# Two groups of 512 tokens with seven block products for the gate and up tiles on cores 4 to 7, groups of 264 and 256 on cores 0 to 3

### What does this kernel compute?

```python
x <- LN1(alpha*x + 0.5*SwiGLU_1(x))     # D = 1024, F = 2816: gate, up = x @ w_up; silu(gate)*up @ w_down
u = x ; h = u @ w_in                    # q | k | v | conv_in | gates
z = q.k / sqrt(d) + b_sb[h]             # 16 heads of 64
A[t,s] = sigmoid(z[t,s]) * prod_{s<j<t} (1 - sigmoid(z[t,j]))     # strictly causal
B = pointwise(swish(LN(depthwise_conv31(GLU(conv_in)))))
x <- LN2(alpha*x + (sigmoid(g_a)*(A@w_proj_a) + sigmoid(g_b)*B) @ w_out)
x <- LN3(alpha*x + 0.5*SwiGLU_2(x))
```

### What was edited?

Cores 4 to 7 get a program of their own, `late_program`, in a memory plan of its own. Cores 0 to 3 keep the old functions with a near group of 264 tokens and a far group of 256. In `late_program` both groups have 512 tokens. A gate tile and an up tile (2 x 128 features), the two halves of the 1024 input channels and the two halves of 512 tokens are taken as a product of 2 by 2 blocks: seven block products of 128 x 512 by 512 x 256 in place of eight. GpSimd makes four sums of weight blocks for each pair of tiles, VectorE and GpSimd make four sums of token blocks once per group, and VectorE puts the products together from PSUM. The own projections are plain float32 products and stand after the feed-forward blocks. The attention takes the 1024 keys of a head at once.

```diff
-NEAR = 2
+NEAR = 1
-FAR = NB - NEAR - 1
+FAR = 2
-CH = TB // 2
+CH = TB
+GROUP = 512
+HALF_TILE = D // 2
+SPAN = GROUP // 2
+            def sum_weights(pool, J):
+                s2, a11, a12, a21, a22, s1, s4 = (raw_unit(J, pos) for pos in range(7))
...
+                pool.tensor_tensor(s1, a21, a22, ALU.add).then_inc(L["w_sum"], 1)
+                pool.tensor_tensor(s2, s1, a11, ALU.subtract).then_inc(L["w_sum"], 1)
+                pool.tensor_tensor(a21, a11, a21, ALU.subtract).then_inc(L["w_sum"], 1)
+                pool.tensor_tensor(s4, a12, s2, ALU.subtract).then_inc(L["w_sum"], 1)
+            def up_pe(pe, J):
+                t, j = divmod(J, FT)
+                for p in range(7):
...
+                    elif p == 4:
+                        pe.wait_ge(L["comb"], 5 * J + 1)
...
+                    pe.wait_ge(L["w_low"], 7 * J + p + 1)
+                    for kb in range(4):
...
+                        for k, (w, x) in enumerate(((high_unit, xop_high), (high_unit, xop_low), (low_unit, xop_high))):
+                            mm = pe.matmul(product_region(J, p), w(J, UNIT_OF[p])[:, rows], x[:, p, kb, :],
+                                           start=(p in (0, 2, 3) and kb == 0 and k == 0), stop=(kb == 3 and k == 2), skip_group_check=True)
+            def down_pe(pe, G):
+                pe.wait_ge(L["d_low"], 2 * G + 2)
+                pe.wait_ge(L["hid_lo"], FT * t + 2 * g + 2)
+                for d in range(KB):
+                    if KB * G + d >= 2:
+                        pe.wait_ge(L["acc"], KB * G + d - 1)
...
+                            mm = pe.matmul(ps[:, 6 + d % 2, :], w[:, k, d * P:(d + 1) * P], x[:, hid_slot(FT * t + 2 * g + k), :],
+            def group_up_dve(dve, J, follower):
+                low_some(dve, follower, (0,))
+                combine(dve, J, 0)
+                low_some(dve, follower, (1,))
+                combine(dve, J, 1)
+                low_some(dve, follower, (2,))
+                combine(dve, J, 2)
+                low_some(dve, follower, (3, 4))
+                combine(dve, J, 3)
+                hidden(dve, J, 0)
+                combine(dve, J, 4)
+                low_some(dve, follower, (5, 6))
+                hidden(dve, J, 1)
+                hidden_low(dve, J)
+            def forward_pe(pe):
+                for t in range(2):
+                    up_pe(pe, FT * t)
+                    for g in range(FG):
+                        up_pe(pe, FT * t + 2 * g + 1)
+                        if 2 * g + 2 < FT:
+                            up_pe(pe, FT * t + 2 * g + 2)
+                        down_pe(pe, G)
...
+            def forward_dve(dve):
...
+                        group_up_dve(dve, J, J + 1 if J + 1 < 2 * FT else None)
+                        if 2 * g + 2 < FT:
+                            group_up_dve(dve, J + 1, None)
+                            for d, some in enumerate(((0, 1), (), (2,), (), (3,), (), (4,), ())):
+                                low_some(dve, J + 2, some)
+                                add_down(dve, G, d)
+                            low_some(dve, J + 2, (5, 6))
+                        elif t == 0:
+                            for c in range(2):
+                                tokens_dve(dve, 1, c)
+                            for d in range(KB):
+                                if d < 7:
+                                    for c in range(2):
+                                        tokens_low(dve, 1, d, c)
+                                add_down(dve, G, d)
...
+            def own_job(pe, name, i):
+                w = place(LATE_PLACE[name, i])
+                for kb in range(KB):
+                    mm = pe.matmul(ps[:, job_bank(n), 0:GROUP - lo], w[:, kb * P:(kb + 1) * P], acc1[:, kb, lo:GROUP],
+                                   start=(kb == 0), stop=(kb == KB - 1))
...
-        first, serving = role(NEW, NB // 2 - 1 - NEAR)
-        _, prompt = role(0, FAR)
+        first, serving = role(NEW, FAR)
+        prompt = late_program()
```

More of the change, by code:

```diff
@@ L116 @@
 LATE = (("k", 2), ("v", 0), ("k", 3), ("k", 4), ("v", 1), ("k", 5), ("k", 6), ("k", 7), ("v", 2), ("v", 3))
-STEPS = [(what, m, part) for what, m in LATE for part in range(2 if what == "k" else FAR)]
+STEPS = [(what, m, part) for what, m in LATE for part in range(2 if what == "k" else V_PARTS)]
 SCORE_AT = (0, 3, 7, 10, 14, 18, 21, 25)
@@ L262, in job_places, with late_tiles @@
         {job: job_kept(jobs[n - 4], new) if n >= 4 else None for n, job in enumerate(jobs)}
+HALF_TILE = D // 2
+SPAN = GROUP // 2
+WINDOW = HIST + P
+UNIT_OF = (1, 0, 3, 5, 2, 4, 6)
+def late_tiles():
+    tiles = []
+    for i in range(KB):
+        tiles += [(name, i) for name in OWNS] + ([("k1", i - 2)] if i >= 2 else [])
+    tiles += [("k1", KB - 2), ("k1", KB - 1)]
+    places = {tile: n % 8 for n, tile in enumerate(tiles)}
+    for m in range(KB):
+        tiles.append(("v1", m))
+        places["v1", m] = 3 + m % 5
+    for name, m, r in (("k2", 0, 6), ("v2", 0, 7), ("v2", 1, 3), ("k2", 1, 4), ("v2", 2, 5), ("k2", 2, 6), ("v2", 3, 4), ("k2", 3, 6),
+                       ("v2", 4, 7), ("v2", 5, 3), ("k2", 4, 6), ("k2", 5, 6), ("v2", 6, 5), ("v2", 7, 4), ("k2", 6, 6), ("k2", 7, 6)):
+        tiles.append((name, m))
+        places[name, m] = r
+    return tiles, places
@@ new lines, with late_jobs @@
+LATE_TILES, LATE_PLACE = late_tiles()
+PARTED = [("k1", m) for m in range(KB)] + [("v1", m) for m in range(KB)] + [
+    ("k2", 0), ("v2", 0), ("v2", 1), ("k2", 1), ("k2", 2), ("v2", 2), ("v2", 3), ("k2", 3), ("k2", 4), ("v2", 4), ("v2", 5),
+    ("k2", 5), ("k2", 6), ("v2", 6), ("v2", 7), ("k2", 7)]
+SHELF_NAME = {"k1": "k", "k2": "k", "v1": "v", "v2": "v"}
+def late_jobs():
+    jobs = []
+    for i in range(KB):
+        jobs += [(name, i) for name in OWNS] + ([("k1", i - 2)] if i >= 2 else [])
+    jobs += [("k1", KB - 2), ("k1", KB - 1)] + [("v1", q, b) for q in range(4) for b in range(4)]
+    far = len(jobs)
+    jobs += [("k2", 0), ("v2", 0, 0)]
+    for m in range(KB):
+        jobs += [("v2", m // 2, 2 * (m % 2))] if m else []
+        jobs += [("k2", m + 1)] if m < KB - 1 else []
+        jobs += [("v2", m // 2, 2 * (m % 2) + 1)] + ([("av", m - 2)] if m >= 2 else [])
+    return jobs + [("av", KB - 2), ("av", KB - 1)], far
@@ new lines @@
+JOBS, FAR_JOB = late_jobs()
+JOB_NO = {job: n for n, job in enumerate(JOBS)}
+LAST_JOB = {(name, m): JOB_NO[(name, m // 2, 3) if name in ("v1", "v2") else (name, m)] + 1 for name, m in LATE_TILES}
+BEFORE_LATE = {tile: max((other for other in LATE_TILES[:n] if LATE_PLACE[other] == LATE_PLACE[tile]),
+                         key=LATE_TILES.index, default=None) for n, tile in enumerate(LATE_TILES)}
+LAST_IN = {LATE_PLACE[tile]: tile for tile in LATE_TILES}
+TAIL_TILES = [("pb", t) for t in range(KB)] + [tile for tile in STREAM[PLACE["pa", 0]:]]
@@ L265 @@
+TAIL_RING = [("c", 2), ("c", 3), ("b", 0), ("b", 1), ("c", 0), ("c", 1)] + [("k2", n) for n in range(4)] + \
+    [("k1", n) for n in range(4)] + [("b", 2), ("b", 3), ("b", 4), ("b", 5)]
 SROWS = H * DQ
@@ L296, in build @@
         S = {n: top.enter_context(nc.semaphore(n)) for n in SEMS}
+        serving_only = [n for n in SEMS if n not in SHARED_SEMS.values() and n != "consts_set" and not n.startswith("xa_in")]
+        L = {name: S[n] for name, n in zip(LATE_SEMS, serving_only)}
+        L.update({name: S[n] for name, n in SHARED_SEMS.items()})
         def sb(name, shape, dt=F32, ctx=top):
@@ L388, in build @@
[L388 to L403, removed]
@@ L404, in build, with part @@
-        hold_ta = sb("hold_ta", [P, 4 * TA])
+        b_rep = sb("b_rep", [P, H])
+        serving_memory = ExitStack()
+        with serving_memory as own_part:
+            def part(name, shape, dt=F32):
+                return sb(name, shape, dt, own_part)
+            part("lead", [P, 512])
+            raw = part("raw", [P, RAW, D])
+            with ExitStack() as c:
+                wh, wl = sb("wh", [P, RING, D], F32R, c), sb("wl", [P, RING, D], F32R, c)
+            with ExitStack() as c:
+                w_ring = sb("w_ring", [P, 2 * RING, D], F32, c)
+            part("hold_w", [P, 2 * RING * D])
+            cy = part("cy", [P, KB, NQ])
+            sig_a, sig_b = part("sig_a", [P, KB, NQ]), part("sig_b", [P, KB, NQ])
+            qt = part("qt", [P, KB, NQ])
+            v_new = part("v_new", [NEW, D])
+            smask = part("smask", [P, NEW])
+            pages_i, rows_i = part("pages_i", [P, GATHERS], I32), part("rows_i", [P, GATHERS], I32)
+            vis, carry = part("vis", [P, FAR]), part("carry", [P, H])
+            with ExitStack() as c:
+                xb = sb("xb", [P, 2, KB, TB], F32R, c)
+            part("hold_xb", [P, 2 * KB * TB])
+            with ExitStack() as c:
+                acc_b = sb("acc_b", [P, KB, TB], F32, c)
+            with ExitStack() as c:
+                kb_all = sb("kb_all", [P, KB, TB], F32, c)
+            with ExitStack() as c:
```

(89 more changed lines are left out.)

1303 lines of the change are left out of this document (1204 added, 99 removed).

### Where does the old version spend its time?

How to read it: one execution, slowest core, us unless ns; L and a number is a source line. 1 busy time by engine, 2 the same in 40 slices (tenths; PEclk the granted TensorE clock), 3 DMA queues, 4 the chain that set the end, 5 groups by cost and what they waited for, 6 DMA issues and landing times.

```text
span 1270.0 us, 21192 instructions; the slowest of 8 cores (1189.9 to 1270.0 us)
## 1 busy us (share of the span) xinstructions
PE 1245.4 (98%) x8788; PEld 1221.6 (96%) x8788; DVE 661.8 (52%) x1115; ACT 476.8 (38%) x699; POOL 315.8 (25%) x166
## 2 busy tenths in 40 slices
PE   6999999999999999999999999999999999999997
PEld 6999999999999999999999999998989999999997
DVE  3222332232567576785764232568667866375443
ACT  4334433222554253443523312447436555311001
POOL 1565555556401102010033333223240000101000
PEclk8999999999999999999999999999999999999999
DMA  6654434442245354453552212231132212598992
GB/s 167 188 161 135 128 117 136 130 123 81 80 146 157 105 155 122 139 159 102 156 162 67 90 51 82 68 76 58 50 104 75 73 38 70 156 302 257 293 296 83
DMA packets 52521, 163.11 MB, mean 128 GB/s; under 512 B 7744, under 2 KB 13376, under 8 KB 52416
## 3 DMA queue, kind: packets, MB, share of 16 engines
q1 hardware_dynamic: 46752, 158.18, 42.7%
q10 hardware_dynamic: 5664, 3.48, 1.0%
HBM read 159.42 MB, written 2.22 MB: 127 GB/s over the span
## 4 chain that ended last, share of the span: by engine, by line
PE 94%; DVE 3%; issue 2%; ACT 1%; ACTq 0%; DVEq 0%
PE ps L549 39%; PE ps L875 11%; PE ps L575 9%; PE ps L673 7%; PE ps L562 4%; PE ps L1798 4%; PE ps L1789 3%; PE ps L2129 3%; PE ps L1026 3%; PE ps L564 2%; PE ps L1600 1%; PE ps L2055 1%; PE ps L1578 1%; PE ps L652 1%; PE ps L1866 1%
## 5 line engine op out<-in xcount | busy, mean ns | idle before, releaser
L487 POOL TENSOR_TENSOR wl<-raw,wh 128x1024 fp32r<-128x1024 f32 x117 | 281.3, 2417 | 625.6 <-ACT wh L482 625.6
L482 ACT CAST wh<-raw 128x1024 fp32r<-128x1024 f32 x202 | 208.2, 1047 | 329.1 <-PE ps L549 122.8
L549 PE MATMUL ps<-xb,wh 128*128 128x320 f32 x1408 | 265.6, 310 | 0.0
L549 PEld LDWEIGHTS ps<-xb,wh 128*128 128x128 f32 x1408 | 220.3, 188 | 1.6 <-issue 1.1
L549 PE MATMUL ps<-xa,wh 128*128 128x384 f32 x800 | 205.1, 338 | 0.0
L549 PE MATMUL ps<-xb,wl 128*128 128x320 f32 x704 | 160.3, 309 | 0.0
L549 PEld LDWEIGHTS ps<-xa,wh 128*128 128x128 f32 x800 | 145.0, 188 | 0.0
L549 PE MATMUL ps<-xa,wl 128*128 128x384 f32 x400 | 135.1, 338 | 0.0
L487 DVE TENSOR_TENSOR wl<-raw,wh 128x1024 fp32r<-128x1024 f32 x85 | 103.2, 1223 | 43.4 <-ACT wh L482 43.4
L549 PEld LDWEIGHTS ps<-xb,wl 128*128 128x128 f32 x704 | 117.7, 188 | 0.0
L955 DVE TENSOR_TENSOR acc_b<-acc_b,ps 128x640 f32<-128x640 f32 x80 | 65.6, 822 | 83.3 <-PE ps L875 83.3
(11 more groups left out here) (228 smaller groups left out, 2229.0 us busy)
## 6 DMA issues: line engine op xcount, KB each, us to landing
raw<-in_w_tiles SPq DMA_DIRECT2D x226, 512.0 KB, 4.6
w_ring<-in_w_tiles SPq DMA_DIRECT2D x66, 512.0 KB, 5.8
acc_b<-in_xb_t SPq DMA_DIRECT2D x8, 320.0 KB, 5.3
raw<-in_w_tiles SPq DMA_DIRECT2D x4, 256.0 KB, 4.1
acc_a<-in_xa_t SPq DMA_DIRECT2D x4, 196.0 KB, 8.7
acc_a<-in_xa_t ACTq DMA_DIRECT2D x4, 196.0 KB, 10.6
x_scratch<-cy ACTq DMA_DIRECT2D x1, 512.0 KB, 3.9
out_k_t<-ka ACTq DMA_DIRECT2D x1, 512.0 KB, 4.3
```

The source lines that it names most:

```text
L482: act.copy(high(n), place(PLACE_OF[n])).then_inc(S["w_high"], 1)
L487: eng.tensor_tensor(low(n), place(PLACE_OF[n]), high(n).bitcast(F32), ALU.subtract) \
L549: mm = pe.matmul(out, w(n, kb * P, (kb + 1) * P), x[:, part, kb, cols], start=(kb == 0 and k == 0), stop=(kb == KB - 1 and k == 2))
```

### What were the times without the change?

| | |
|---|---|
| Time, median of 3 runs | 1272.43 us (1271.31 to 1272.58) |
| The profiled execution: its own time, its span | 1271.81 us, 1270.0 us |
| Cores 0 to 3: span, granted clock | 1189.9 to 1205.0 us, 0.927 to 0.929 |
| Cores 4 to 7: span, granted clock | 1269.2 to 1270.0 us, 0.994 to 0.995 |
| Slowest core, TensorE busy | 1245.4 us, 98% of the span |
| VectorE, ScalarE, GpSimd busy | 661.8, 476.8, 315.8 us |
| DMA | 163.11 MB, mean 128 GB/s |
| Chain that ended last | TensorE 94%, VectorE 3%, issue 2%, ScalarE 1% |

### What was expected?

TensorE columns and waits on cores 4 to 7 were taken to bound the kernel: 66 us saved, 55 us back in waits, token parts and later start, 11 to 13 us net, giving 1258 us, range 1226 to 1289.

### Faster or slower?

The kernel now needs 20.1% more time.

| | before | after |
|---|---|---|
| Time, median | 1272.51 us | 1530.55 us (1522.85 to 1537.29) |
| Ratio | | 1.201, 95% interval 1.191 to 1.211 |
| Span of the profiled execution | 1270.0 us | 1531.7 us |
| Cores 0 to 3 | 1189.9 to 1205.0 us | 1089.4 to 1106.4 us |
| Cores 4 to 7 | 1269.2 to 1270.0 us | 1491.9 to 1531.7 us |

A forecast was written before the change was run, and what follows sets the result against it.

The forecast's parts named there:

- Seven block products in place of eight save 59 us of TensorE: Gate and up tiles, cores 4 to 7: 3696 matmuls of 256 columns at 118 ns, 436 us against 495 us before.
- the 61 forecast: TensorE saving on feed-forward tiles: 59 us from gate and up tiles, 2 us from down tiles at 512 columns.
- The third output of a pair of down tiles waits 2 us for VectorE's first add, 40 us in 20 pairs: Down tiles: with two PSUM banks per pair, the third output waits for the first `add_down`, 2 us in each of 20 pairs.
- an elementwise chain of 4.8 us: VectorE and ScalarE work after the last block product, through the add, with hand-overs; two outputs of 1.4 us cover 2.8.
- TensorE works at the speed of the rows: Cores 4 to 7: granted clock 0.99; 256-column matmuls cost 117 ns, or 129 ns just behind a wait.
- 48 us of waits: Feed-forward block: 40 us at third down outputs, about 8 us between the groups while VectorE makes new token parts.
- The late stages keep their work and may win a few us: Late stages, no longer cut into near and far, may hide their small waits better by a few us.
- The strongest way to the other side: the chain at each down pair takes 6 us, 20 waits of 3.2 us and some in the products cost 80 us, 1287 us: Down pairs and block products: a longer elementwise chain makes the kernel slower, 1287 us; slower overall had chance 0.32.
- the 15 us for the token parts and the later start: Between groups, new token parts made beside the last down tiles cost about 8 us; the later first tile about 7 us.
- Cores 0 to 3 stay off the end: Cores 0 to 3 lose columns, 712 to 520, and do not set the end time.

### Why was the prediction wrong?

The forecast was 1258 us with 0.58 for faster; measured were 1530.55 us against 1272.51, 20% slower. Its steps, one by one:

**Seven block products in place of eight save 59 us of TensorE.** Near right. 3696 matmuls of 256 columns at 120 ns (84 in 10.09 us) are 444 us, and the 3168 matmuls before were 495 us: 51 us. The down tiles took 240 us (1056 at 227 ns) where the rates of the kernel before give 248, so that the two together saved 59 us of the 61 forecast. In a kernel in which the waits had been taken away, by filling GpSimd's results with constants and doing the first add in front, the round of 168 products and 48 down matmuls lasted 31.06 us, just its matmuls.

**The third output of a pair of down tiles waits 2 us for VectorE's first add, 40 us in 20 pairs.** This is the step that failed, and its fault is the duration of VectorE's operations; between the pairs the forecast had no wait at all. The forecast summed an elementwise chain of 4.8 us from rows of the kernel before, in which a low part of 384 columns had taken 0.71 us, and gave 1.3 us to two weight parts and 0.8 us to that of the hidden values. Those rows come from stages in which VectorE and GpSimd seldom had such work at once, and the 0.71 us is a mean that hides the hold-up: 20 of the 22 took 0.56 us, and the two beside a low part on GpSimd took 1.91 and 2.45 us. The forecast took the mean for an operation that is always a little longer. In the changed kernel GpSimd computes 4 sums for each tile pair, about 1.5 us each, and low parts of the down tiles of 2.6 us, all with both operands in SBUF. VectorE's low parts of weights took 0.68 us clear of them and 1.98 us beside them (101 of 294), the longest 2.9. So the third down output waited 3.7 us on average (up to 5.4) in place of 2, and a wait that the forecast did not have, 3.4 us before the fifth product of every other tile, arose because two low parts of the next tile take 2.5 us each ahead of the putting together.

The Trainium skill, "SBUF — State Buffer", section "Who interferes with whom", says that a VectorE instruction with two SBUF inputs contends with a GpSimd instruction that reads SBUF, not with one that only writes it, and that one which takes at most one input from SBUF, outside VectorE's two-port modes, does not. The trace agrees: the low parts went from 0.68 to 1.98 us, while the adds from PSUM kept 0.68 beside GpSimd and 0.69 clear of it, and beside GpSimd fills, which read nothing, 86 low parts took 0.68.

The proof is by runs. With GpSimd writing constants where it had computed, reading nothing, the kernel took 1342.1 us, 188 us less. The wait inside the products was gone but for five times, and that at the down output was 1.9 us: the 2 us of the forecast. A fill takes 0.53 us where a sum took 1.5, but VectorE had waited for GpSimd's results only once in the block, for 4.2 us, so what this run took away is GpSimd's reading beside VectorE. So the chain of work at the down pair had been forecast rightly, and its time failed by what ran beside it. With full arithmetic and only the order changed, so that VectorE does the first add of each down pair before the low part of the hidden values and the low parts of weights, it took 1435.1 us, 95 us less. With both, 1281.9 us. The two savings alone sum to 283 us and together they are 249, so they share some 34 us.

**TensorE works at the speed of the rows.** The forecast had no term for the clock. Behind each wait the matmuls ran at the lower of the two levels, 1.2 GHz, for a while: the products started 213 ns apart in place of 120, so that the first 36 took 7.0 to 7.2 us in place of 4.3, and the first 36 of the down tiles 10.6 us in place of 8.2. The mean granted clock from 100 to 700 us was 0.86. With matmuls of no use put into the waits, the same counts took 4.6 and 8.2 us and a round on core 4 took 39.2 us in place of 40.0 to 44.6, though no other engine's work was shortened; the kernel took 1481.6 us, 49 us less (40 us on the average of cores 4 to 7). By this run the clock is a cost of its own. The Trainium skill, "TensorE: Matmul & The Clock Gate", section "HAM oscillation — how this bites in real kernels", describes such waits that put the array back to 1.2 GHz again and again; the trace agrees, 199 ns a product behind a wait against 120.

The terms add up. One round of two tile pairs and a down pair, 43.6 us on core 6, holds 31.1 us of matmuls at full clock; in it the products waited 3.4 us, the 36 behind that wait took 2.6 us more than at full clock, the third down output waited 4.0 us and the 36 matmuls behind it took 2.4 us more, 12.4 us in all. Over the whole block on core 6, gaps of over 0.75 us between the starts of matmuls sum to 194 us from 51 to 1010 us, and the other starts at the low clock lie 219 us apart in all where at full clock they would take 117: 102 us are lost. That is 296 us, some 10 us of matmuls within the gaps included, where the forecast had 48 us of waits. The block ended at 1011 us, where 684 us of matmuls, 25 us of start and the 48 us of the forecast put it at 757, 254 us earlier; the few us between the two counts lie mostly in the start. The 102 us are what TensorE lost to the low clock; the run with filled waits brought 49 us of them back.

Thus the main cause of the 258 us is that the elementwise work which seven products need, on VectorE and GpSimd together, is lengthened by GpSimd's reads (0.68 us becoming 1.98 us on average beside them) until TensorE waits twice in most rounds and loses its clock behind each wait. GpSimd reading nothing brought back 188 us, and undoing the seven products with the first add in front 222 us.

That last run takes eight plain products in the same program, with all arithmetic done: 1308.6 us, though TensorE has 528 matmuls more. Against seven products with the first add in front (1435.1 us) it is 127 us less, which is what the seven products alone cost in that order.

**The late stages keep their work and may win a few us.** Wrong by about 20 us: of the 272 us between forecast and measurement 254 lie in the block. They lasted 520 us with TensorE busy for 94%, with pauses of 32 us in all, where the kernel before had 4 us of such pauses from 850 us on. Most of them are waits for low parts of weights that GpSimd makes (total us, times, longest):

```profile
PE ps L3047 <- POOL wb_low L2991: 15.4, 6, 4.4
PE ps L3033 <- POOL wb_low L2991: 6.2, 1, 6.2
```

With eight plain products the late stages have 33 us of such pauses, so that they stand for some 29 of the 36 us by which that kernel (1308.6 us) is slower than the one before. Which of the pauses could be had back was not tried.

**The strongest way to the other side: the chain at each down pair takes 6 us, 20 waits of 3.2 us and some in the products cost 80 us, 1287 us.** It had the right place and the right engine, and 3.2 us against the 3.7 us measured. It left the waits inside the products nearly out and had no term for the clock. Its sum is also short: with 66 us saved and 80 us lost, the 15 us for the token parts and the later start, which the main sum has, are left out, and with them it is 1301 us. Measured were 1530.55 us.

**Cores 0 to 3 stay off the end.** Right, 1089 to 1106 us.

### What carries over to other kernels?

A scheme that saves TensorE columns by sums of operands is paid on VectorE and GpSimd; cost it by rows in which both run together with two operands in SBUF, and look at the minimum, median and maximum of a row, since a mean of 0.71 us stood here for 0.56 and 2.2 us; and count the elementwise work of a whole round against the TensorE time of that round: here VectorE was busy for 418 us of 600 while its low parts were held up, and for 252 us of 600 with eight plain products. Put what releases TensorE first in VectorE's order. And where a plan leaves TensorE a wait of some microseconds in each round, add the slow matmuls behind it: here TensorE lost 102 us to them beside 194 us of gaps, and filling the waits brought 49 us back.

### What did the runs show of the hardware?

VectorE's subtraction of 128 x 512 in float32 with both operands in SBUF took 0.68 us clear of GpSimd, 0.68 us beside GpSimd fills and 1.98 us on average, up to 2.9, beside GpSimd operations that read.

The low clock behind the waits cost 102 us where the gaps themselves were 194 us. A wait of 1.9 us in the run with constant fills brought it back at times: one down part behind it took 8.50 us for 36 matmuls, the next 10.04 us.

In the run with filled waits cores 6 and 7 had a granted clock of neither full nor half in two stretches of 163 us, from 64 and from 531 us. Core 6, 100 to 200 us, TensorE busy all the time, clock 0.81:

```profile
100.00:200.00 100.00, 100.00 (x598) 94.02 (x598) 61.72 (x87) 28.14 (x50) 40.10 (x23) 0.81 0.29 83
```

In the first stretch 36 down matmuls took 9.45 us, where core 4 needed 8.20. Such stretches came on neighbouring pairs of cores: 2 and 3, and 4 and 5, in the profiled execution of the changed kernel, 0 and 1, and 6 and 7, in that with filled waits. There were none on any core of the kernel before, though cores 4 to 7 were busy for 98% of their spans, nor with eight plain products. In the run with filled waits a round within them took 43.9 us on cores 6 and 7, while cores 4 and 5 took 39.2. In the changed kernel core 5, which had them, still ended first of its four cores. What brings them is open.
